# Gathering the rows of four experts at once, already transposed, in steps behind the up products of a mixture-of-experts layer

### Which function is being tuned?

```python
h = h + (merged @ w_out)                      # S5 and mLSTM branches, before the part that matters here
xt = rmsnorm(h, g_ffn)                        # 320 x 1024
top_val, top_idx = lax.top_k(xt @ w_router + b_router, 4)
top_w = jax.nn.softmax(top_val, axis=-1)
# for each expert e, on its rows xb = xt[tok]:
g = jnp.minimum(xb @ w_gate[e] + b_gate[e], 7.0)
u = jnp.clip(xb @ w_up[e] + b_up[e], -7.0, 7.0)
rows = (g * jax.nn.sigmoid(1.702 * g) * (u + 1.0)) @ w_down[e] + b_down[e]
out = zeros.at[row_tok].add(rows * row_w)     # added to h
gate = jax.nn.sigmoid(rmsnorm(h, g_ple) @ w_ple_gate)
h = h + gate * (p @ w_ple_proj)               # "PLE"
y = rmsnorm(h, g_final)
```

### Which lines change?

- The rows of four experts (256 slot columns) are gathered together, and directly in transposed form: `x3` is now the stationary operand, `sel` (now four experts wide) the moving one. The result needs no transposes; ScalarE copies it out with the gain as its scale. Copy to `xs`, `gather_T` and `x_evac` are left out in the loop.
- This gather of a group of four is cut into four steps of two 128-row blocks; one step stands behind the up product of each expert, for the group after it, in two sets of buffers that alternate.
- The first expert of all is still gathered the old way. The other three of the first group are gathered (192 columns) in step 0 behind its up product and steps 1 to 3 behind its down product; expert 1 waits for them. The steps for the second group stand behind the up products of experts 1, 2 and 3, and the fourth behind the down product of expert 3.
- The PLE rest follows there, behind the fourth expert, and no longer behind the sixteenth.
- The last group has no steps. The transposes of the weights go to bank 7, the normalised tokens are stored in the column order that the steps want, and buffers move.

```diff
@@ ScalarE
+            a(x3[64:128, 2, 0:512], x3[0:64, 2, 512:1024], ACT.Copy).then_inc(x_folded, 1)
...
-            with act.Fori(0, MID) as p:
-                pair_act(p)
+            def step_act(n, buf, j, c0=0, banks=STEP_BANK[0]):
+                act.wait_ge(step_done, n + 1)
+                for h2 in range(2):
+                    k = j + 4 * h2
+                    a(xT[buf][k][:, c0:GS], bank[banks[h2]][:, c0:GS], ACT.Copy,
+                      scale=gain[:, k:k + 1]).then_inc(step_ready, 1)
+
+            def group_act(g, buf, first=False, last=False):
+                for i in range(QG):
+                    e = g * QG + i
+                    experts_act(e)
+                    if first and i == 0:
+                        step_act(0, 0, 0, SLOTS)
+                        down_act(e)
+                        y_act(e, 0)
+                        for j in range(1, 4):
+                            step_act(j, 0, j, SLOTS, STEP_BANK[j % 2])
+                        continue
+                    if first:
+                        step_act(3 + i, 1, i - 1)
+                    elif not last:
+                        step_act(g * 4 + (4 + i), 1 - buf, i)
+                    down_act(e)
+                    y_act(e, i % 2)
+                    if first and i == 3:
+                        step_act(7, 1, 3)
+
+            group_act(0, 0, first=True)
             for n in range(1, 6):
                 pj_evac(n)
...
@@ VectorE
+            link(V.tensor_copy(rk[64:128, 2, 0:NE], rk[0:64, 2, 0:NE]))
-            select(0)
+            select(0, 0, 2)
             hot(0)
+            select(2, 2, 2)
...
-                weigh(wt[:, :, bass.ds(e0, 2)].unsqueeze(3), p)
-                x_evac(e0 + 1)
-                dve.wait_ge(gath_done, e0 + 2)
-                dve.wait_ge(selw_ready, p + 2)
-                select(e0 + 2)
...
+            def select_next(g):
+                dve.wait_ge(step_done, g * 4 + 4)
+                dve.wait_ge(selw_ready, g + 2)
+                select(g * QG + QG, 0, QG)
+
+            def group_dve(g, first=False, last=False):
+                for i in range(QG):
+                    e, s_ = g * QG + i, g * 2 + i // 2
+                    gate_part(e)
+                    if i % 2 == 0:
+                        accumulate(s_, range(4))
+                    if i == 0:
+                        weigh(g * QG, QG, g + 2)
+                        if not (first or last):
+                            select_next(g)
+                    up_part(e)
+                    hot(e + 1)
+                    if i % 2 == 0:
+                        accumulate(s_, (4,))
+                    else:
+                        p_evac(s_ + 1)
+                    if first and i == 0:
+                        select_next(g)
...
@@ TensorE
             def ple_rest():
-                pe.wait_ge(acc_add, 2 + 5 * MID)
+                pe.wait_ge(acc_add, 2 + 5 * 2)
+                pe.wait_ge(pw_ready, 3)
...
+            def gather_step(j, chosen, evacuated=None, a0=0, banks=STEP_BANK[0]):
+                pe.wait_ge(sel_ready, chosen)
+                if evacuated is not None:
+                    pe.wait_ge(step_ready, evacuated)
+                out = [bank[b][:, a0 * SLOTS:GS] for b in banks]
+                for h2 in range(2):
+                    k = j + 4 * h2
+                    for tt in range(2):
+                        mm_(out[h2], x3[:, tt, k * P:k * P + P], sel[:, tt, a0:QG, :].rearrange("p a s -> p (a s)"), start=tt == 0, stop=False)
+                for h2 in range(2):
+                    r = slice(64 * h2, 64 * h2 + 64)
+                    last = mm_(out[h2], x3[r, 2, j * P:j * P + P], sel[r, 2, a0:QG, :].rearrange("p a s -> p (a s)"), start=False, stop=True)
+                last.then_inc(step_done, 1)
...
-            def pair(p):
-                e0 = p * 2
-                gate_up(e0, e0 + 1, p)
-                gather(p + 1, 1)
-                hidden_T(e0)
-                gather_T(e0 + 1)
-                scatter_last(p)
-                down(e0)
-                gate_up(e0 + 1, e0 + 2)
-                gather(p + 2, 0)
-                hidden_T(e0 + 1)
-                gather_T(e0 + 2)
-                weights_T(p + 1)
-                down(e0 + 1)
-
-            with pe.Fori(0, MID) as p:
-                pair(p)
+            def group(g, buf, first=False, last=False):
+                for i in range(QG):
+                    e, s_ = g * QG + i, g * 2 + i // 2
+                    if i == 0 and first:
+                        pe.wait_ge(xsT_ready, 1)
+                    elif i == 0 or first and i == 1:
+                        pe.wait_ge(step_ready, g * 8 + 8)
+                    gate_up(e, buf, i, s_ if i % 2 == 0 else None)
+                    if first and i == 0:
+                        pe.wait_ge(x_folded, 1)
+                        gather_step(0, 2, None, 1)
+                    elif first:
+                        gather_step(i - 1, 3, 6 + 2 * i)
+                    elif not last:
+                        gather_step(i, g + 3, g * 8 + (8 + 2 * i))
+                    hidden_T(e)
+                    if i % 2 == 0:
+                        scatter_last(s_)
+                    else:
+                        weights_T(s_ + 1, g + 2, i - 1)
+                    down(e)
+                    if first and i == 0:
+                        pe.wait_ge(acc_add, 6)
+                        for j in range(1, 4):
+                            gather_step(j, 2, 2 * j - 2 if j > 1 else None, 1, STEP_BANK[j % 2])
+                    elif first and i == 3:
+                        gather_step(3, 3, 14)
+
+            group(0, 0, first=True)
             ple_rest()
-            with pe.Fori(MID, NR) as p:
-                pair(p)
+            with pe.Fori(0, NG // 2 - 1) as p:
+                group(p * 2 + 1, 1)
+                group(p * 2 + 2, 0)
+            group(NG - 1, 1, last=True)
```

### Where does the old version spend its time?

The page is one execution under the profiler, slowest core; times in us unless marked ns, Lnnn a source line. Parts: engine busy times, 40 slices in busy tenths (PEclk is TensorE's granted clock), DMA queues, the critical chain, the costliest instruction groups (busy, mean ns, idle before and its releaser), DMA issues.

```text
span 1324.4 us, 14239 instructions
## 1 busy us (share of the span) xinstructions
PE 1286.8 (97%) x5761; PEld 548.2 (41%) x5761; DVE 414.4 (31%) x675; ACT 245.4 (19%) x437; POOL 35.0 (3%) x52
## 2 busy tenths in 40 slices
PE   7999999999999999999999999999999999999986
PEld 5666577755333333333333333333333333333332
DVE  5589944423312122221221211221222212122224
ACT  4455341102101111111010111101010101010033
POOL 3011110010000000000000000000000000000000
PEclk9999999999999999999999999999999999999998
DMA  9433254094599999999999999999999999999941
GB/s 289 124 96 127 64 145 146 25 344 195 228 404 429 429 428 428 429 428 430 430 429 429 428 428 428 428 429 429 429 429 428 428 429 428 429 430 429 429 172 40
DMA packets 61835, 448.36 MB, mean 339 GB/s; under 512 B 5036, under 2 KB 32528, under 8 KB 36976
## 3 DMA queue, kind: packets, MB, share of 16 engines
q1 hardware_dynamic: 60992, 446.84, 82.2%
q0 software_dynamic: 816, 1.15, 0.4%
HBM read 444.13 MB, written 3.84 MB: 338 GB/s over the span
## 4 chain that ended last, share of the span: by engine, by line
PE 82%; DVE 8%; DMA 8%; issue 1%; ACT 1%; DVEq 0%; ACTq 0%; SPq 0%
PE bank L1644 45%; DMA ring<-in_w_up 7%; PE bank L1316 7%; PE bank L1612 6%; PE bank L1655 5%; PE bank L1546 3%; PE bank L1430 2%; PE bank L1669 2%; PE bank L1733 2%; PE bank L1619 2%; PE bank L1678 1%; PE bank L1660 1%; PE bank L1294 1%; PE bank L1585 1%; PE bank L1450 1%
## 5 line engine op out<-in xcount | busy, mean ns | idle before, releaser
L1644 PE MATMUL bank<-ring,hnT 128*64 128x512 f32 x3072 | 677.4, 594 | 3.5 <-DMA ring<-in_w_up 3.5
L1644 PEld LDWEIGHTS bank<-ring,hnT 128*64 128x64 f32 x3072 | 214.2, 137 | 448.4 <-issue 438.0
L1316 PE MATMUL bank<-hnT,ring 128*128 128x320 f32 x576 | 169.5, 446 | 0.5 <-DVE hnT L802 0.5
L1188 DVE TENSOR_SCALAR zT<-bank 128x512 f32<-128x512 f32 x32 | 22.1, 692 | 429.1 <-PE bank L1644 429.1
L1316 PEld LDWEIGHTS bank<-hnT,ring 128*128 128x128 f32 x576 | 107.9, 194 | 46.2 <-issue 6.6
L1612 PE MATMUL bank<-xkv,zT 128*64 128x512 f32 x396 | 92.1, 600 | 1.2 <-DVE zT L1126 1.2
L1192 DVE TENSOR_SCALAR zT<-bank 128x512 f32<-128x512 f32 x32 | 22.1, 692 | 204.7 <-PE bank L1644 204.7
L724 ACT ACTIVATE att<-bank 64x512 f32<-64x512 f32 x64 | 37.9, 592 | 250.0 <-PE bank L1644 249.3
L688 ACT ACTIVATE hnT<-bank 128x512 f32<-128x512 f32 x33 | 19.7, 597 | 332.0 <-PE bank L1612 332.0
L1204 DVE TENSOR_TENSOR zT<-zT,bank 128x512 f32<-128x512 f32 x85 | 58.4, 687 | 70.7 <-PE bank L1660 44.8
L1655 PE MATMUL bank<-att,zT 128*128 128x512 f32 x136 | 66.1, 619 | 1.3 <-ACT att L724 1.3
(11 more groups left out here) (379 smaller groups left out, 828.2 us busy)
## 6 DMA issues: line engine op xcount, KB each, us to landing
ring<-in_w_up SPq DMA_DIRECT2D x64, 2048.0 KB, 19.7
ring<-in_w_gate SPq DMA_DIRECT2D x64, 2048.0 KB, 18.4
ring<-in_w_down SPq DMA_DIRECT2D x64, 2048.0 KB, 18.1
ring<-in_w_in SPq DMA_DIRECT2D x18, 1024.0 KB, 5.6
ring<-in_w_out SPq DMA_DIRECT2D x4, 1024.0 KB, 9.2
ring<-in_w_ple_gate SPq DMA_DIRECT2D x2, 2048.0 KB, 23.5
ring<-in_w_ssm_up SPq DMA_DIRECT2D x2, 1024.0 KB, 5.0
ring<-in_state_ml_c SPq DMA_DIRECT2D x4, 512.0 KB, 6.1
```

The lines of the kernel that those rows point to most:

```text
L1316: last = mm_(bank[z_bank(n)][:, 0:NT], wz[:, k, half * P:half * P + P], hn3[:, k, :], start=k == 0, stop=k == KD - 1)
L1644: last = mm_(dst[64 * hf:64 * hf + 64, :], srcT[:, (k % 4) * P + 64 * (k // 4):(k % 4) * P + 64 * (k // 4) + 64], w3(s, 2, D)[:, k % 2, 51 ...
```

### What were the times without the change?

| what | value |
|---|---|
| time, median of 3 runs | 1325.62 us (1324.87 to 1328.53) |
| span of the profiled execution | 1324.4 us |
| PE busy | 1286.8 us (97% of the span) |
| DVE busy / ACT busy | 414.4 us (31%) / 245.4 us (19%) |
| bytes read from HBM | 444.13 MB, mean 338 GB/s over the span |
| chain that ended last, by engine | PE 82%, DVE 8%, DMA 8%, issue 1%, ACT 1% |

### What happened to the run time?

The kernel now needs 1.3% more time.

The changed kernel takes 1343.37 us (median of four runs, 1343.09 to 1347.08) and the kernel before 1326.72 us. The ratio is 1.0134, with a 95% interval of 1.0117 to 1.0151: about 17 us slower, well above the forecast.

The account below looks back on a forecast made before the run. The prediction took the weight stream (DMA at 428 GB/s) to set the pace; two dry pauses of 3.5 us each, less 1 us at the tail, made +6 us: 1331.5 us, range 1326 to 1338.

Parts of the forecast that it names:

- the sum: Whole kernel: two dry pauses of the weight stream less the tail's gain, +3.5 +3.5 -1 = +6 us.
- the saved TensorE work: Expert loop: about 40 us in all would become waiting behind the weight stream and buy nothing.
- TensorE already waited a little before: Expert loop before the change: TensorE's work about 57 us a pair, against 58.8 us for the pair's weights.
- the saving: Each expert: gather 2.74 us and transposes 0.75 us replaced by a step of 2.1 us, some 1.3 us saved.
- the PLE rest behind expert 3: With a step, 6.74 us plus about 1 us of waits, backlog some two loads: queue dry 3 to 4 us.
- the three steps behind expert 0: Between expert 0's down product and expert 1's gate, about 1.6 us each: queue dry for 3 to 4 us.
- the tail: Behind the last load: keeps about 1 us of gain, as the last expert has no gather.

### Why was the prediction wrong?

The direction was right and so was the main mechanism, a weight stream that runs dry; the size was not, as two terms of the sum were too small and two costs were not in it. The forecast was 1331.5 us (1326 to 1338), 6 us slower; the kernel takes 1343.4 us, 17 us slower.

**The main cause:** the weights must stream without a break, as they set the pace, and the change broke the stream twice in its first group (12.6 us of the 21.0 below), delayed its start (3.4 us) and, as far as can be told, slowed it by a longer loop body (5.0 us). From expert 0's first product to the second half of the last up product the changed kernel takes 21.0 us more (933.4 and not 912.4 us). That distance was read in one profiled execution of each kernel. Put back or left out one after another, the parts are:

| what was changed | distance, us | difference |
|---|---|---|
| the changed kernel | 933.4 | |
| PLE rest put back behind a late expert | 925.8 | 7.6 |
| and matmuls of constants that keep the clock up at the start | 922.4 | 3.4 |
| and, with more of them at the end, no steps between expert 0 and expert 1 | 917.4 | 5.0 |
| the kernel before | 912.4 | 5.0 |
| the kernel before with four pairs written out in a pass | 918.8 | (6.4) |

Of the 21.0 us the end gives back 3.0 us (68.6 and not 71.6 us behind that point) and the stages before the loop were 1.15 us shorter in that execution, which leaves 16.9 us, the difference of the two profiled spans (1341.3 and 1324.4 us).

Point by point:

- *That the saved TensorE work would buy nothing, as the stream sets the pace:* right. Late in the loop the stream runs at 428 GB/s before and after, and TensorE's busy share there falls from 99.9 to 95.7%. That TensorE already waited a little before was hardly so: from 420 to 1260 us it waited 3.5 us for loads in all, near the end. Until then its pair of 57.0 us against the stream's 58.7 let a backlog of loads grow, and that is what covers a late pause: with the gathers left out a pair took 58.3 us, and at the PLE rest the stream did run dry (368 GB/s). And the saving was put at 1.3 us an expert and is 0.5: a pair takes 56.07 us and not 57.04 where no load is waited for, as a step takes 2.55 us and not 2.1, and the down product waits 0.5 us for ScalarE in every odd expert. With a stream lightened by a twelfth, the changed kernel took 1326.3 us and the kernel before 1323.8 us. So even with the stream out of the way it does not win: the pauses of the first group then fall on TensorE, and the starts of passes and the last group took some 11 us more than a pair of 56.07 us would give.
- *That the PLE rest behind expert 3 would leave the queue dry for 3 to 4 us:* the mechanism is right, the term was mis-sized; it is 7.6 us. Its row, 6.74 us, held 15 of the 20 instructions, as the view began in the middle of it. The whole is 8.99 us, the pause 12.5 us with its step and its wait, and the stream lost 8.4 us from 470 to 510 us. In the kernel before, the same move alone costs 6.6 us of that distance and takes the time from 1328.1 to 1334.4 us.
- *That the three steps behind expert 0 would cost 3 to 4 us:* mis-sized as well; about 5 us (5.0 in the table; 5.3 and 5.4 between kernels that differ in the steps alone, clock set apart). Each takes 2.02 us and not 1.6, and the pause is 7.0 us. At that point there is no backlog of loads, so most of a pause on TensorE goes into the stream. In the time this isn't shown: without the steps the medians were only 0.2 and 1.8 us lower, while the first expert began 3.6 and 2.8 us later in the profiled executions.
- *The start, for which the sum had no term:* it cost 3.4 us. VectorE's work ahead of the first gather grew a little, TensorE's wait there went from 1.19 to 1.79 us, and the half clock, which in the kernel before fell on the gather (334 to 337 us), fell on the gate product that frees the first slots (340 to 346 us): 9.64 us and not 7.09. With matmuls of constants in the waits the clock stayed up and 3.4 us of that distance came back (1.6 us in the median). The Trainium skill says the same of the mechanism ("TensorE: Matmul & The Clock Gate", Part 1): the clock is gated to half by default, and activity releases it; the trace agrees, with a granted clock of 0.50 without those matmuls and 1.00 with them.
- *The length of the loop body, for which the sum had no term either:* the changed loop has eight experts in a pass, because its buffers alternate between groups of four. Writing out eight in the kernel before, with the same work, makes it 4.6 us slower (1331.75 us), raises the instruction packets from 18 to 50, and brings waits of 1.9 and 2.5 us at the start of passes; four experts in a pass bring 22 packets and cost nothing, and writing out only ScalarE's and VectorE's loops costs nothing. The last 5.0 us of the table fit this cost. That it is the same in the changed kernel is argued, not shown: from the same 50 packets, the same waits (2.1 and 2.8 us) and the same ragged end of the stream; its loop can't be shortened without other buffers, and that wasn't tried. Its packets are also not all of one kind: its loop has three passes, and two groups are written out beside it, so part of the 50 is code that runs once. Nor is it settled whether the waits or the DMA time of the packets does it; as the longer body cost the stream only some 1.2 us from 620 to 1240 us, with the DMA share at 1.01, and the rest at a ragged end, the packets are the likelier. By the timeline's counts a pair has 263 matmuls, each with its weight load, so four pairs are by estimate about 2,100 instructions and two pairs 1,050. The Trainium skill ("Runtime: NRT & Kernel Launch", Instruction fetch mechanics) gives TensorE room for 2048 instructions, refilled in blocks of 16 KiB; the trace agrees, with packets of 16 KB (0.82 MB in 50). It also says that the fetch is mostly hidden; here it was not.
- *That the tail gains 1 us:* the end gained 3.0 us in the profiled execution, since the transposes behind the last scatter no longer waited 2.4 us; the wait for SwiGLU (2.25 us), which the missing last gather lays bare, took part of the gather's time back.

### What carries over to other kernels?

When a stream of weights sets the pace, count first where its queue has no backlog: a pause there costs most of its length (7.0 us cost about 5), 9 us of PLE products behind the twentieth expert left the rate at 427 GB/s or more, and work saved on the engine that waits buys nothing but backlog. Before a duration goes into a sum, see that its row is whole (the count of its instructions tells), and look at how long the loop body becomes when a change has to write out more of it. Matmuls of constants in the waits just before a critical product hold TensorE's clock up; with them and two pairs in a pass the kernel before came to 1323.2 us, 0.26% faster.

### What did the runs show of the hardware?

- A loop body of eight experts on TensorE is loaded again in every pass, in packets of 16 KB: four passes brought 32 packets more, spread over the whole loop. One of four experts isn't loaded again: no packet came from 560 to 810 us. The longer body cost 4.6 us in 1327.
- Less work can be slower: without the gathers of 31 experts (3.5 us each) the kernel before took 1334.3 us and not 1328.1. TensorE then waited 2.25 us for SwiGLU in every expert and its next products ran partly at half clock (8.28 us and not 7.09), so that a pair took 58.3 us and not 57.0; the backlog of loads no longer covered the PLE rest, and the stream fell to 368 GB/s behind it.
- The half clock lands on other instructions from one kernel to the next, and even with the same code ahead of the loop: the gather for expert 0 took 4.27 us in the kernel before and 2.79 us in the same kernel with a lighter stream. It moved single terms by 1.5 to 3 us.
